# A fused layer's recurrence on eight cores: its engines' queues put in another order

### Which function is being tuned?

```python
def wkv_scan(state0, r, decay, k, v, kk, a, reverse, emit):
    def step(S, inp):
        r_t, w_t, k_t, v_t, kk_t, a_t = inp
        s_kk = jnp.einsum('bhvk,bhk->bhv', S, kk_t)
        S = S * w_t[:, :, None, :] - s_kk[..., None] * (kk_t * a_t)[:, :, None, :] + v_t[..., None] * k_t[:, :, None, :]
        y = jnp.einsum('bhvk,bhk->bhv', S, r_t) if emit else None
        return S, y
```

### What was edited?

No instruction of arithmetic is added or taken away; the queues of PE, ACT and DVE are laid out in another order in the recurrence. DVE's operands are split into five pieces (reading, rates, removal, key_scale, written), each with its own semaphore; picks, identity and substitution count on one semaphore, block_step, and each piece waits for the one it needs when it is its turn, in place of Link's wait at once. keys goes ahead of the picks. from_keys gets its waits to itself, and from_values waits for the first turn only.

```diff
         def outs(self, v):
             pe = self.eng
+            pe.wait_ge(now_done, v - EMIT + 1)
...
-            act.wait_ge(block_done, v + 1)
+            act.wait_ge(block_step, SUB * (v + 1))
...
+        def rates(self, v):
+            dve = self.eng
+            dve.wait_ge(exp_done, v + 1)
+            dve.wait_ge(th_done, v + 1)
+            wait(dve, bk_done, v)
+            nc.vector.scalar_tensor_tensor(a_e[:], th[:, 1], 1.0, inv[:], ALU.add, ALU.mult).then_inc(rate_done, 1)
...
+        def substitute(self, v, steps):
+            dve, x = self.eng, x_block[v % 2]
+            for n in steps:
+                j = BLOCK - 2 - n // 3
+                right = slice(j + 1, BLOCK)
+                dve.wait_ge(block_step, SUB * v + PICKS + 1 + n)
...
 (tensor)
+                if blocked:
+                    t.scores(v + 1)
                 if says:
                     t.y_values(v - 1, 0)
                 if solved:
                     t.rhs(v - 1, 0)
-                if blocked:
-                    t.scores(v + 1)
...
                 if here:
-                    t.level_x(v, 1)
+                    t.level_xt(v, 1)
+                if blocked:
+                    t.turns(v + 1, 0)
                 if solved:
                     t.solve(v - 1, 1)
-                if blocked:
-                    t.turns(v + 1, 0)
                 if here:
                     t.level_w(v, 2)
-                    t.level_x(v, 2)
                 if solved and not says:
                     t.from_keys(v - 1, 1)
-                if blocked:
-                    t.turns(v + 1, 1)
+                if here:
+                    t.level_xt(v, 2)
                 if says:
                     t.y_solved(v - 1, 1)
                 if solved and not says:
                     t.ends(v - 1, 1)
                 if here:
+                    t.from_values(v)
                     t.level_w(v, 3)
-                    t.from_values(v)
-                    t.level_x(v, 3)
+                if blocked:
+                    t.turns(v + 1, 1)
+                if here:
+                    t.from_keys(v, 0)
+                    t.level_xt(v, 3)
...
 (scalar)
+                if blocked:
+                    t.scores(v + 1)
                 if solved:
                     t.rhs(v - 1, 0)
-                if blocked:
-                    t.scores(v + 1)
...
+                if made:
+                    t.exps(v + 2)
+                    t.key_factors(v + 2)
                 if solved:
                     t.solve(v - 1, 1)
-                if made:
-                    t.exps(v + 2)
+                if here:
+                    t.x(v, 2)
                 if blocked:
                     t.turns(v + 1, 0)
-                if made:
-                    t.key_factors(v + 2)
-                if here:
-                    t.x(v, 2)
...
 (vector)
-                    t.blocks(v + 1)
                     t.keys(v + 1)
+                    t.pick(v + 1, range(0, 8))
+                    t.identity(v + 1)
...
-                    t.substitute(v + 1, range(4, 2, -1))
+                    t.substitute(v + 1, range(6, 9))
+                if made:
+                    t.reading(v + 2)
                 if here:
                     t.level(v, 2)
                 if blocked:
-                    t.substitute(v + 1, range(2, 1, -1))
+                    t.substitute(v + 1, range(9, 12))
+                if made:
+                    t.rates(v + 2)
+                    t.removal(v + 2)
+                if here:
+                    t.turn(v, 2)
+                if made:
+                    t.key_scale(v + 2)
                 if solved and not emits(v - 1):
                     t.update(v - 1, 1)
                 if here:
-                    t.turn(v, 2)
-                if made:
-                    t.operands(v + 2)
-                if here:
                     t.level(v, 3)
                 if blocked:
-                    t.substitute(v + 1, range(1, -1, -1))
-                    t.blocks_done()
+                    t.substitute(v + 1, range(12, 15))
+                if made:
+                    t.written(v + 2)
+                if blocked:
+                    t.substitute(v + 1, range(15, 21))
```

More of the change, by code:

```diff
@@ L926, in cumulate, with reading @@
                                          ell[:].rearrange("p h t -> p (h t)"), 0.0, ALU.mult, ALU.add).then_inc(cum_done, 1)
-        def operands(self, v):
-            dve, link = self.eng, self.link
+        def reading(self, v):
+            dve = self.eng
             dve.wait_ge(exp_done, v + 1)
+            nc.vector.tensor_tensor(ar[v % 4][:], seg(kk, slice(0, PAIRS), v), ar[v % 4][:], ALU.mult).then_inc(ar_done, 1)
+            if emits(v):
+                nc.vector.tensor_tensor(ar_now[v % 2], seg(keep.r, slice(0, PAIRS), v), ar_now[v % 2], ALU.mult).then_inc(now_done, 1)
@@ L940, in operands, with written, pick @@
             dve.wait_ge(gain_done, v + 1)
-            link(nc.vector.tensor_tensor(g_e[:], g_e[:], inv[:], ALU.mult))
+            nc.vector.tensor_tensor(g_e[:], g_e[:], inv[:], ALU.mult).then_inc(scale_done, 1)
+        def written(self, v):
+            dve = self.eng
+            dve.wait_ge(scale_done, v + 1)
             nc.vector.tensor_tensor(bk[v % 2][:, 1], seg(rk, slice(T_K, T_K + PAIRS), v), g_e[:], ALU.mult).then_inc(key_done, 1)
-        def blocks(self, v):
-            dve, link = self.eng, self.link
+        def pick(self, v, parts):
+            dve = self.eng
@@ L947, in blocks @@
             dve.wait_ge(raw_done, v + 1)
-            for b in range(NEAR // BLOCK):
+            for b in parts:
+                wait(dve, block_step, SUB * v + b)
                 at = slice(b * BLOCK, (b + 1) * BLOCK)
-                link(nc.vector.copy_predicated(block[:].rearrange("p (e u) t -> p e u t", e=2),
-                                               keep.m_block[:, :, at].rearrange("p (e u) t -> p e u t", e=2), raw[v % 2][:, :, 0, :, at]))
-            wait(dve, x1t_done, v - 1)
@@ L953, in blocks, with identity @@
-            nc.vector.tensor_tensor(x_block[v % 2][:], block[:], keep.block_ident[:], ALU.add)
+                nc.vector.copy_predicated(block[:].rearrange("p (e u) t -> p e u t", e=2),
+                                          keep.m_block[:, :, at].rearrange("p (e u) t -> p e u t", e=2),
+                                          raw[v % 2][:, :, 0, :, at]).then_inc(block_step, 1)
+        def identity(self, v):
+            dve = self.eng
+            dve.wait_ge(block_step, SUB * v + PICKS)
+            wait(dve, x1t_done, v - 1)
+            nc.vector.tensor_tensor(x_block[v % 2][:], block[:], keep.block_ident[:], ALU.add).then_inc(block_step, 1)
@@ new lines, in substitute @@
+        def substitute(self, v, steps):
[4 more added lines that the diff above has]
+                dve.wait_ge(block_step, SUB * v + PICKS + 1 + n)
+                if n % 3 == 0:
+                    row_j = [i - i % BLOCK + j for i in range(32)]
+                    nc.vector.stream_shuffle(row[:, :, right], x[:, :, right], row_j).then_inc(block_step, 1)
+                elif n % 3 == 1:
+                    nc.vector.tensor_tensor(row[:, :, right], row[:, :, right],
+                                            block[:, :, j:j + 1].broadcast_to([P, HEADS, BLOCK - 1 - j]), ALU.mult).then_inc(block_step, 1)
+                else:
+                    nc.vector.tensor_tensor(x[:, :, right], x[:, :, right], row[:, :, right], ALU.add).then_inc(block_step, 1)
@@ L958, in keys @@
             dve.wait_ge(raw_done, v + 1)
-            self.link(nc.vector.copy_predicated(kept[v % 3][:], keep.m_strict[:].rearrange("p (e u) t -> p e u t", e=2), raw[v % 2][:, :, 1]))
-            dve.sem_inc(kept_done, 1)
+            nc.vector.copy_predicated(kept[v % 3][:], keep.m_strict[:].rearrange("p (e u) t -> p e u t", e=2),
+                                      raw[v % 2][:, :, 1]).then_inc(kept_done, 1)
         def outs(self, v):
@@ L969, in outs @@
             last.then_inc(out_done, 1)
[L971 to L981, removed]
         def level(self, v, n):
@@ L1164, in _ @@
                 if blocked:
-                    t.substitute(v + 1, range(6, 5, -1))
+                    t.substitute(v + 1, range(0, 3))
                 if solved:
@@ L1172, in _ @@
                 if blocked:
-                    t.substitute(v + 1, range(5, 4, -1))
+                    t.substitute(v + 1, range(3, 6))
                 if here:
```

31 lines of the change are left out of this document (17 added, 14 removed).

### Where does the old version spend its time?

The page is one execution under the profiler, slowest core; times in us unless marked ns, Lnnn a source line. Parts: engine busy times, 40 slices in busy tenths (PEclk is TensorE's granted clock), DMA queues, the critical chain, the costliest instruction groups (busy, mean ns, idle before and its releaser), DMA issues. The chain is left out here.

```text
span 894.9 us, 19991 instructions; the slowest of 8 cores (884.8 to 894.9 us)
## 1 busy us (share of the span) xinstructions
PE 738.5 (83%) x8580; PEld 556.5 (62%) x8580; DVE 431.2 (48%) x992; ACT 308.6 (34%) x668; POOL 105.9 (12%) x205
## 2 busy tenths in 40 slices
PE   5967999999995877767777777657798989979996
PEld 1345877888884266666666666656654446769942
DVE  1388268730112547767677766764247004333222
ACT  3354122200200456556455566532232224530001
POOL 8523212121202000000000001000030400000000
PEclk9969999999997979999999999978979999999999
DMA  9920101001214500000000003000066845007750
GB/s 267 334 87 24 48 23 48 24 24 48 67 63 147 167 23 3 3 3 3 2 4 2 3 3 120 2 3 2 3 240 186 299 122 208 1 1 249 269 212 24
DMA packets 16892, 75.14 MB, mean 84 GB/s; under 512 B 1826, under 2 KB 2082, under 8 KB 14500
## 3 DMA queue, kind: packets, MB, share of 16 engines
q1 hardware_dynamic: 16372, 71.90, 23.9%
q10 hardware_dynamic: 432, 1.97, 0.6%
HBM read 71.37 MB, written 2.49 MB: 83 GB/s over the span
## 5 line engine op out<-in xcount | busy, mean ns | idle before, releaser
L393 PE MATMUL in_ps<-h_hi,in_hi 128*128 128x512 f32 (+1 forms) x312 | 80.6, 367 | 9.0 <-ACT h_hi L523 9.0
L393 PE MATMUL in_ps<-h_lo,in_hi 128*128 128x512 f32 (+1 forms) x312 | 79.4, 363 | 3.1 <-DVE h_lo L426 1.4
L393 PE MATMUL in_ps<-h_hi,in_lo 128*128 128x512 f32 (+1 forms) x312 | 78.9, 362 | 0.0
L705 PE MATMUL w_ps<-xm,raw 64*64 64x64 f32 x1248 | 48.0, 230 | 34.1 <-DVE xm L996 33.8
L705 PEld LDWEIGHTS w_ps<-xm,raw 64*64 64x64 f32 x1248 | 42.4, 143 | 40.8 <-DVE xm L996 40.8
L393 PEld LDWEIGHTS in_ps<-h_hi,in_hi 128*128 128x128 f32 x312 | 53.1, 192 | 19.6 <-ACT h_hi L523 10.3
L393 PEld LDWEIGHTS in_ps<-h_lo,in_hi 128*128 128x128 f32 x312 | 52.4, 190 | 14.3 <-DVE h_lo L426 3.2
L393 PEld LDWEIGHTS in_ps<-h_hi,in_lo 128*128 128x128 f32 x312 | 52.5, 190 | 10.0 <-POOL in_lo L476 0.5
L695 PE MATMUL xt_ps<-xt,wp 64*64 64x64 f32 x832 | 30.0, 222 | 25.5 <-DVE wp L986 25.4
L476 POOL TENSOR_TENSOR in_lo<-in_raw,in_hi 128x1024 fp32r<-128x1024 f32 x13 | 32.1, 2466 | 154.7 <-ACT in_hi L496 154.7
L950 DVE COPY_PREDICATED block<-m_block,raw 128x64 f32<-128x64 uint8 x104 | 24.3, 234 | 46.6 <-ACT raw L862 43.4
(11 more groups left out here) (285 smaller groups left out, 1420.5 us busy)
## 6 DMA issues: line engine op xcount, KB each, us to landing
rk<-w_in_dram SPq DMA_DIRECT2D x22, 512.0 KB, 6.0
wm<-wm_dram SPq DMA_DIRECT2D x8, 1024.0 KB, 19.3
in_raw<-w_in_dram SPq DMA_DIRECT2D x16, 512.0 KB, 3.6
rk<-w_merge_dram SPq DMA_DIRECT2D x3, 2048.0 KB, 7.7
gate_raw<-w_merge_dram SPq DMA_DIRECT2D x3, 2048.0 KB, 11.5
br_w<-w_merge_dram SPq DMA_DIRECT2D x6, 1024.0 KB, 14.3
x_in<-x_dram SPq DMA_DIRECT2D x10, 512.0 KB, 22.6
po_w<-w_out_dram SPq DMA_DIRECT2D x1, 4096.0 KB, 15.5
```

The costliest lines, as they stand in the source:

```text
L393: last = nc.tensor.matmul(out_ps[:, b, a:e], w[:, b, k * P:(k + 1) * P], h[:, k, a:e], start=k == 0 and w is w_hi and h is hi, stop=k == K ...
L705: last = nc.tensor.matmul(w_ps[rows(x), h, :], raw[v % 2][rows(x), h // PAIRS, 0, h % PAIRS, :], xm[rows(x), h, :], start=True, stop=True)
```

### How fast was the old version?

| what | us |
|---|---|
| median of 3 runs | 898.56 |
| lowest and highest run | 898.14 and 944.98 |
| the profiled execution | 896.64 |
| its span on core 3, the slowest | 894.9 |
| spans of the 8 cores | 884.8 to 894.9 |
| recurrence, from its first copy of scores to its last update of a state | 302.8 to 644.4 |

### What did the forecast say?

The order of the queues in the recurrence was taken as the limit. Iterations with a swap (34), without (11) and the ends summed to 52 us: 844.6 to 846.5; range 834 to 870 (0.8), own range 836 to 858.

### What happened to the run time?

Faster: a run takes 7.0% less time than it did.

The changed kernel takes 834.53 us (median, 834.34 to 837.4) against 898.35 for the kernel before in the same comparison: ratio 0.9302, 95% interval 0.9275 to 0.9329. That is 62.7 us less by the ratio, where 52 were forecast. A ratio compares only executions in which no die of the chip ran slow.

A forecast was written before the change was run, and what follows sets the result against it.

The forecast's parts named there:

- What bounds the kernel: Recurrence: no engine is full, the order of the queues is the limit; DVE waits 58.0 us in ten iterations.
- The walk: One recurrence iteration laid out queue by queue: gain 5.7 us with a swap, 4.5 without; DVE becomes full.
- S': Start of the next iteration's first score matmul on PE, put at S+18.9 with a swap.
- S: Start of an iteration's first score matmul on PE, the zero of its times; put at L+1.98.
- L: Start of level 3 on DVE at the end of the iteration before; swap done at L+4.4.
- What the walk leaves out, the clock: TensorE's lower clock level on the path adds 0.9 us a step: 19.8 with a swap, 19.4 without.
- The sum: Recurrence gains: 34 with a swap, 11 without, iteration 0 2, ahead of it 1, iteration 11 4: 52 us.
- the case above 62: Whole kernel: a gain of more than 62 us; chance 0.03.
- Second: Rival: a wait moves instead of going, the 2.24 us ahead of the second update stay: 868; chance 0.20.
- Third: Rival: first scores wait for the late key and the loop shifts with them; about 890; chance 0.10.
- Fourth: Rival: slower, PE at the lower clock throughout, 917; needs a granted clock below 0.6; chance 0.05.
- The row (0.61 against 0.72): DVE start-to-start us, nobody waiting against waited for; dropped waits after unrelated instructions worth up to 0.9 a step.

The follow-up runs named there:

- The four parts undone: Changed kernel, one part undone each: scores behind rhs; DVE's five operands together; PE's second turn ahead of ends; ACT's second-half queue as before: 857, 864, 863, 853 us.
- the filled kernel: Kernel before in its own order, plus idle transposes where PE stands, the first 8 only where there is a swap: ratio 1.0018, 900 us.
- The kernel with two of the parts: Kernel before with scores ahead of rhs on PE and ACT, and DVE's operands split and moved: ratio 0.9871.
- changed, scores late: Changed kernel with scores behind the state product rhs again on PE and ACT: 857 us.
- changed, operands together: Changed kernel with DVE's five operand pieces together again between the last transpose and the second update: ratio 0.9616, 864 us.

### Why was the prediction right, and where it was not?

*What bounds the kernel.* Right: DVE stood 58.0 us in ten iterations, and 47.3 of these went, beside level 3, which no longer stands behind operands.

*The walk.* It held almost to the row. It said S' = S+18.9 with a swap and 18.5 without; measured 18.65 to 18.83, and 18.50 to 18.66. Against S = 474.68: raw at S+1.22 (said 1.22), the spread ends at 5.13 (5.48), first transpose at 5.25 (5.51), second at 10.06 (10.26), last at 14.64 (14.87), level 3 at 16.63 (16.92). The four parts undone came to 21, 28, 27 and 18 us, against 18 to 20, 27, 22 and 16 expected. One step missed both ways: the scores started at L+2.18 (said 1.98) and the swap ended at S+1.98 (said 2.42), so DVE stood 0.37 for raw where the walk had no wait; kept still started at S+2.34.

*What the walk leaves out, the clock.* This is the term that was mis-sized, with the wrong sign. I added 0.9 us an iteration, 9 in all, for stretches at the lower level. The changed kernel has none: granted clock 1.00 over the ten (0.86 in iteration 11). And I wrote that DVE's queue hid the slow stretches of the kernel before; it did so for the product at 485.61 (its iteration took 24.47 us at 0.93), but by the filled kernel such stretches cost 3.2 us in eight iterations on the slowest core, which the change got back. The Trainium skill, page TensorE: Matmul & The Clock Gate, Part 1, says that activity releases the throttle; by that the 0.9 had to shrink in the denser queue, and the changed kernel's trace agrees (1.00). The kernel with two of the parts goes the other way: its iterations are shorter than before's too, and its clock fell from 0.95 to 0.87.

*The sum.* Ten iterations gave 55.5 us, I had 45 (44.8 before rounding). With the walk's 18.9 and 18.5 and no clock term it would have been 187.8 us for the ten; measured 190.4 (for the first eight 150.0 by the walk, 149.7 measured). And I took before's ten as 7 x 24.64 + 3 x 23.05 = 241.6 though the earlier trace rows gives 245.9: those 4.3 us were mostly slow iterations. The ten came out 6.4 shorter than the 196.8 of the forecast, and 6.4 and 4.3 make the 10.7. Iteration 11 gave 4.5 (4), the last 0.5 (0); from the first copy to raw to xinv of step 0 it was 3.9 (3), in which iteration 0 gave 2.9 (2) and the one ahead of it 1.05 (1). Against the sum of 64.4 stand the 1.8 and 0.65 us outside the recurrence, where I had said that nothing would move by over 1; the eight cores of the kernel before make their first copy of scores between 298.4 and 303.2, so the 1.8 is no more than they differ among themselves.

*What was luck.* The forecast was 844.6 to 846.5 and its own range ended at 836. That the time still fell inside the wider range is a matter of 0.5 us, and the gain of 62.7 by the ratio is the case above 62, to which I gave 0.03.

*The rivals.* Second: no wait moved in steady state; in iteration 9 DVE stood 1.09 for xt. Third: scores wait for the key product, but PE's last product gives way at the same time (written ends at 474.43, PE's product at 474.55, scores start at 474.68). Fourth: not here, but a lower clock is real in the neighbourhood. The kernel with two of the parts has 0.87 and loses 2.3 us an iteration by it on its slowest core, far from the fall below 0.6 that the rival needs.

*The waits.* The row (0.61 against 0.72) held: 0.5 to 0.6 us an iteration for one wait at once behind each, and more where two waits stand ahead of an instruction. The Trainium skill, page VectorE: DVE Perf Modes, section "The DRAIN you can't avoid", has semaphores between chained Vector instructions cost nothing; here they cost 0.1 to 0.15 us each where unrelated work follows, and the measurement decides.

### What carries over to other kernels?

Where no engine is full and each has its own queue, lay one period out by hand from the rows, wait by wait, on all engines at once; here that gave the period to 0.1 us, while a lone part of it (operands moved) gave nothing. The price of such a change isn't the sum of its parts: judge an order whole. Then look at TensorE's clock in the new order, on every core: here one better order lost at the lower level part of what it had gained (23.9 us an iteration in place of 21.66), and no run here shows how to foretell that from the waits.

### What did the runs show of the hardware that I had not expected?

- The same two waits of PE (1.87 and 1.71 us, with work between them) stand in iterations at a granted clock of 0.86 and in others at 1.00, in one kernel and one execution. One wait of 2.25 us beside others of at most 0.9 goes with 1.00 in three iterations and 0.92 in a fourth (changed, scores late); one of 2.38 beside 0.96 goes with 0.88 to 0.99 (changed, operands together). The changed kernel, whose PE stands 0.97 us at the longest in the eight iterations, has 1.00 on all cores.
- A second wait ahead of a small DVE instruction, already fulfilled, takes some 0.07 us: 0.30 against 0.23 from one start to the next. At a clock of 1.00 an iteration takes 20.1 to 20.3 us in place of 18.5 to 18.7; with the slow ones that came with it (21.5 to 23.0 us at a clock of 0.85 to 0.92) the kernel lost 31 us.
- The iteration in which the gate weights load (DMA share 0.39 over it) takes 20.8 us and not 18.8 in the changed kernel; 0.6 is one more operand of that step. The next one, with the same operand and a DMA share of 0.01, takes 19.9. In the first PE's second rhs stood 0.75 us in mid-run for "issue", with no instruction to wait for. What held it is open.
